# Encoder block on 8 cores: three convolution units moved from the first attention chunk to the second, the convolution rows loaded behind four stores, tanh two steps later

**Profiler page.** One profiled execution on the slowest core, in us unless ns is written; L12 is line 12 of the kernel. 1 busy time (PEld: TensorE's weight loads), 2 busy tenths in 40 slices (PEclk: granted clock), 3 DMA queues, 4 the chain that ended last, 5 costly groups with the idle time before them and its releaser, 6 DMA issues.

```text
span 2878.7 us, 64198 instructions; the slowest of 8 cores (2865.4 to 2878.7 us)
## 1 busy us (share of the span) xinstructions
PE 2493.9 (87%) x19582; PEld 1592.1 (55%) x19582; DVE 1904.9 (66%) x3375; ACT 1877.0 (65%) x2792; POOL 820.4 (28%) x822
## 2 busy tenths in 40 slices
PE   5997988878888889988988998998898998988866
PEld 2443545445565566556655665665665665665544
DVE  3553555547667767767767767767867767768776
ACT  2433555648768768768767767777777777767442
POOL 1333333321133133133132132133133133133242
PEclk9998999989999999999999999999999999999998
DMA  6324433453244344344344344344344344354474
GB/s 163 102 74 69 87 73 85 88 126 105 77 144 135 99 144 138 97 144 130 104 143 127 104 143 122 110 146 128 108 145 129 108 145 128 103 156 140 128 210 143
DMA packets 212166, 349.00 MB, mean 121 GB/s; under 512 B 39776, under 2 KB 105056, under 8 KB 210784
## 3 DMA queue, kind: packets, MB, share of 16 engines
q1 hardware_dynamic: 208672, 319.21, 37.5%
q0 software_dynamic: 3168, 25.69, 5.4%
HBM read 324.36 MB, written 61.34 MB: 134 GB/s over the span
## 4 chain that ended last, share of the span: by engine, by line
PE 52%; DVE 23%; issue 11%; ACT 4%; DMA 4%; POOL 3%; DVEq 1%; SPq 0%; ACTq 0%; POOLq 0%
PE PS L910 10%; PE PS L853 10%; PE PS L841 10%; PE PS L922 6%; PE PS L884 4%; PE PS L897 3%; DVE u L1298 3%; DVE g L1298 2%; PE PS L796 2%; PE PS L798 2%; DVE u L1296 2%; DVE at L1335 2%; PE PS L792 2%; ACT pT L1092 2%; DVE fb L1375 1%
## 5 line engine op out<-in xcount | busy, mean ns | idle before, releaser
L1092 ACT ACTIVATE pT<-PS,tab 128x768 bf16<-128x768 f32 (+1 forms) x1280 | 1099.2, 878 | 238.8 <-PE PS L841 140.3
L910 PE MATMUL PS<-h,w 128*128 128x386 bf16 (+1 forms) x3872 | 781.7, 330 | 68.0 <-DVE fb L1278 28.6
L841 PE MATMUL PS<-qz,kT 128*128 128x384 bf16 (+1 forms) x2816 | 687.7, 327 | 162.4 <-ACT pT L1092 113.5
L853 PE MATMUL PS<-vt,pT 128*128 128x129 bf16 x8192 | 685.8, 222 | 27.3 <-DVE acc L1195 13.9
L853 PEld LDWEIGHTS PS<-vt,pT 128*128 128x128 bf16 x8192 | 576.5, 99 | 216.7 <-issue 51.1
L910 PEld LDWEIGHTS PS<-h,w 128*128 128x128 bf16 x3872 | 383.1, 100 | 330.9 <-issue 111.2
L734 POOL TENSOR_TENSOR u<-g,u 128x384 f32<-128x384 f32 (+1 forms) x242 | 257.3, 1063 | 926.8 <-DVE u L1300 922.2
L922 PE MATMUL PS<-at,wd 128*128 128x384 bf16 (+1 forms) x1936 | 383.0, 323 | 21.8 <-DVE fb L1275 10.5
L841 PEld LDWEIGHTS PS<-qz,kT 128*128 128x128 bf16 x2816 | 218.1, 99 | 219.4 <-issue 203.5
L922 PEld LDWEIGHTS PS<-at,wd 128*128 128x128 bf16 x1936 | 188.2, 98 | 145.1 <-issue 35.5
L1298 DVE SCALAR_TENSOR_TENSOR g<-rg,par,g 128x384 f32<-128x384 f32 (+1 forms) x242 | 177.4, 733 | 115.3 <-ACT g L1033 114.9
(11 more groups left out here) (111 smaller groups left out, 2685.5 us busy)
## 6 DMA issues: line engine op xcount, KB each, us to landing
w<-wup_s SPq DMA_DIRECT2D x484, 256.0 KB, 2.8
wd<-wdn_s SPq DMA_DIRECT2D x176, 352.0 KB, 3.5
w<-wout_s SPq DMA_DIRECT2D x88, 256.0 KB, 2.9
xr<-xT SPq DMA_DIRECT2D x80, 192.0 KB, 3.7
x_s<-mix SPq DMA_DIRECT2D x40, 384.0 KB, 5.2
xt<-xT SPq DMA_DIRECT2D x7, 2048.0 KB, 10.2
xr<-x_s SPq DMA_DIRECT2D x72, 192.0 KB, 2.9
yT<-fb SPq DMA_DIRECT2D x36, 384.0 KB, 3.6
```

The source lines that it names most:

```text
L841: ins = e.matmul(ps[2 * (DN.pos[g] % 2) + m][:, 0:n], kT[h][:, kb * 128:(kb + 1) * 128], qz[f % 4][:, m, 0:n], start=True, stop=True)
L853: ins = e.matmul(ps[4 + m][:, 129 * s:129 * (s + 1)], pT[g % NPT][:, m, s * 128:(s + 1) * 128], vt[:, kb, h, 0:129], start=(ST.first[g] an ...
L910: ins = e.matmul(o[:, 0:nn], w8[r8 % NW8][:, k, :], h2[:, k, 0:nn], start=(k == 0), stop=(k == 7))
L1092: e.activation(pT[g % NPT][:, :, 0:n], sc_pair(g, n), AF.Exp, bias=tcol(col), scale=0.125).then_inc(a_ex, 1)
```

**Old kernel.**

| | before |
|---|---|
| time, median of 3 runs | 2884.83 us (2880.77 to 2886.76) |
| the profiled execution | 2880.31 us, span 2878.7 us |
| spans of the 8 cores | 2865.4 to 2878.7 us |
| mean granted TensorE clock, by core | 0.965 to 0.973 of full speed |
| TensorE busy | 2493.9 us (87%) |
| VectorE busy | 1904.9 us (66%) |
| ScalarE busy | 1877.0 us (65%) |
| GpSimd busy | 820.4 us (28%) |

**Computes.**

```python
def reference(x, ...):                      # x (8, 4096, 1024)
    h = rms_norm(x, g_mix_pre)
    u = h @ w_mix_in                        # 1024 -> 3072
    # B * conv3(C * h_in): 512 channels, then RMSNorm in groups of 64
    y_conv = short_conv_mixer(u[..., :1536], conv_w, g_conv_out)
    # 4 heads x 2 softmaxes of width 64, values of width 128, ALiBi, (p1 - lam * p2) @ v
    y_att = diff_attention(u[..., 1536:], lam, g_subln, lambda_init)
    mix = concatenate([y_conv, y_att]) @ w_mix_out
    x = x + rms_norm(mix, g_mix_post)
    h = rms_norm(x, g_ffn_pre)
    g, v = split(dwconv3(h @ w_up, ffn_conv_w, ffn_conv_b))     # 1024 -> 2 x 2816
    return x + rms_norm((silu(g) * v) @ w_down, g_ffn_post)     # 2816 -> 1024
```

**Change tried.** Three units of the convolution (33, 34, 35) and the B product of unit 32 stand at the head of chunk 1's list and are dealt out with the rest; the special place at step 130 and the hold to step 140 are gone. The load of `ycw` for chunk 0 waits for four stores (units 0, 9, 18, 27, those whose columns chunk 0 needs) and for unit 35's C product, no longer for all 36; its SBUF place moves under `hsb`, and `rs` under `ch`. Tanh goes from 5 steps behind its G product to 7, at most to one before the G product that takes its buffer; `at` follows one step behind tanh, and GpSimd's product goes from 3 to 4 steps behind U. `TAIL_RATE` (units to a step in the tail) goes from 7 to 5. The four lambda vectors come in a tensor of their own, and an identity matrix that nothing uses is dropped.

```diff
-LAG = 5
-TAIL_RATE = 7
+LAG = 7
+TAIL_RATE = 5
+NCARRY = 3
 def window_products(c):
     if c == 0:
-        for i in range(NCONV + 1):
-            if i < NCONV:
-                out += [("H", i, 0), ("C", i, 0)]
-            if 0 < i < NCONV:
+        for i in range(NCONV - NCARRY):
+            out += [("H", i, 0), ("C", i, 0)]
+            if i > 0:
                 out.append(("B", i - 1, 0))
         return out
...
+    if c == 1:
+        for i in range(NCONV - NCARRY, NCONV):
+            out += [("H", i, 0), ("C", i, 0), ("B", i - 1, 0)]
+        out.append(("B", NCONV - 1, 0))
...
 class Dense:
-            turns = [(128 + 2, ("B", NCONV - 1, 0))] if c == 1 else []
-            at, left, count, hold = 0, UNITS[todo[0][0]], 0, 128 + 12 if c == 1 else -1
+            at, left, count, hold = 0, UNITS[todo[0][0]], 0, -1
...
+    rs = [A.alloc("rs12", [128, 388], F32), A.alloc("rs3", [128, 388], F32)]
+    rs.insert(0, rs[0])
+    A.off = OFF_H
+    ycw = A.alloc("ycw", [128, 4, CW], BF16)
     wd = [A.alloc(f"wd{i}", [128, 11, 128], BF16) for i in range(NWD)]
-    ycw = A.alloc("ycw", [128, 4, CW], BF16)
...
+    def tanh_at(b, j):
+        jj = 22 * b + j + NGB
+        s = due("G", b, j) + LAG
+        return s if jj >= 22 * NCH else min(s, due("G", jj // 22, jj % 22) - 1)
...
 def sp_ycw(e):
                 if b == 0:
-                    yield turn_of(NCONV - 1) + 4
-                    for d in d_yo:
-                        e.wait_ge(d, 16 * NCONV // 4)
+                    yield due("C", NCONV - 1, 0) + 2
+                    e.wait_ge(v_d, v_at("C", NCONV - 1, 0))
+                    for fc in range(4):
+                        e.wait_ge(d_yo[NCW * fc % 4], 16 * (NCW * fc // 4 + 1))
                 else:
                     yield due("M", b - 1, 7)
+                    if b == 1:
+                        for d in d_yo:
+                            e.wait_ge(d, 16 * NCONV // 4)
...
 def pool_gu(e):
-                    yield min(due("U", b, j) + 3, at_by(b, j))
+                    yield min(due("U", b, j) + 4, tanh_at(b, j), at_by(b, j))
...
 def act_t(e):
-                    yield due("G", b, j) + LAG
+                    yield tanh_at(b, j)
...
 def dve_at(e):
-                    yield min(due("G", b, j) + LAG + 1, at_by(b, j))
+                    yield min(tanh_at(b, j) + 1, at_by(b, j))
...
 def dve_program(e):
             e.wait_ge(d_par, 16)
-            e.tensor_tensor(lt[:, 0:64], par[:, P_LQ1:P_LQ1 + 64], par[:, P_LK1:P_LK1 + 64], op=ALU.mult).then_inc(v_lt, 1)
-            e.tensor_tensor(lt[:, 64:128], par[:, P_LQ2:P_LQ2 + 64], par[:, P_LK2:P_LK2 + 64], op=ALU.mult).then_inc(v_lt, 1)
-            e.wait_ge(v_lt, 2)
+            e.wait_ge(d_lam, 16)
+            e.tensor_tensor(lt[:, :], lam[:, 0:128], lam[:, 128:256], op=ALU.mult).then_inc(v_lt, 1)
+            e.wait_ge(v_lt, 1)
```

More of the change, by code:

```diff
@@ L21 @@
 P_CW, P_GCONV, P_FW, P_FB = 32, 44, 49, 181
[L22 to L27, removed]
+P_GROW = 225
+NPAR = 353
+CB_OD, CB_B64 = 0, 128
+NCB = 256
 CW = 384
@@ L43, in _chunks, with pack_params @@
     return np.ascontiguousarray(v.reshape(n, 128).T)
-def pack_params(g_mix_pre, conv_w, g_conv_out, lambda_q1, lambda_k1, lambda_q2, lambda_k2,
-                g_subln, g_mix_post, g_ffn_pre, ffn_conv_w, ffn_conv_b, g_ffn_post):
+def pack_params(g_mix_pre, conv_w, g_conv_out, g_subln, g_mix_post, g_ffn_pre, ffn_conv_w, ffn_conv_b, g_ffn_post):
     par = np.zeros((128, NPAR), np.float32)
@@ L63, in pack_params @@
     par[:, P_GROW:P_GROW + 128] = g_subln[0][None, :]
[L64 to L67, removed]
     return par
@@ L72, in const_tables @@
     cb = np.zeros((128, NCB), np.float32)
-    cb[:, CB_ID:CB_ID + 128] = np.eye(128)
     cb[:, CB_OD:CB_OD + 128] = 1.0 / 1024.0
@@ L209, in __init__ @@
                     fresh = at == len(todo) or left == UNITS[todo[at][0]]
[L210 to L216, removed]
                     if count >= target or g < hold or s >= 0 and self.q[g] >= CAP and target - count < 40:
@@ L232, in __init__ @@
                         left = UNITS[todo[at][0]] if at < len(todo) else 0
-            assert at == len(todo) and not turns, (c, at, len(todo), turns)
+            assert at == len(todo) , (c, at, len(todo))
         todo = window_products(NCH)
@@ L287, in build_program @@
     par_d = nc.dram_tensor("par", [128, NPAR], F32, kind="ExternalInput").ap()
+    lam_d = nc.dram_tensor("lam", [128, 256], F32, kind="ExternalInput").ap()
     cb_d = nc.dram_tensor("cb", [128, NCB], BF16, kind="ExternalInput").ap()
@@ L333, in build_program @@
     ch = [A.alloc(f"ch{i}", [128, 458], F32) for i in range(2)]
+    OFF_H = A.off
     hsb = [A.alloc(f"hsb{i}", [128, 458], F32) for i in range(2)]
@@ L351, in build_program @@
     lt = A.alloc("lt", [128, 128], F32)
+    lam = A.alloc("lam", [128, 256], F32)
     A.off = OFF_F
@@ L362, in build_program @@
     A.off = OFF_C
+    rs = [A.alloc("rs12", [128, 388], F32), A.alloc("rs3", [128, 388], F32)]
+    rs.insert(0, rs[0])
+    assert A.off <= OFF_H
+    A.off = OFF_H
+    ycw = A.alloc("ycw", [128, 4, CW], BF16)
     wd = [A.alloc(f"wd{i}", [128, 11, 128], BF16) for i in range(NWD)]
-    ycw = A.alloc("ycw", [128, 4, CW], BF16)
     u0 += [A.alloc(f"u0{i}", [128, 388], F32) for i in (1, 2)]
@@ L367, in build_program @@
         r.append(A.alloc(f"{x}2", [128, 388], F32))
-    rs = [A.alloc("rs12", [128, 388], F32), A.alloc("rs3", [128, 388], F32)]
-    rs.insert(0, rs[0])
     xr = [A.alloc(f"xr{i}", [128, 388], F32) for i in range(NXR)]
-    ident = cbt[:, CB_ID:CB_ID + 128]
     ones_d = cbt[:, CB_OD:CB_OD + 128]
@@ L434, in S @@
             return st.enter_context(nc.semaphore(name))
-        d_par, d_cb, d_tab, d_wout, d_wup, d_wdn = (S(x) for x in ("d_par", "d_cb", "d_tab", "d_wout", "d_wup", "d_wdn"))
+        d_par, d_lam, d_cb, d_tab, d_wout, d_wup, d_wdn = (S(x) for x in ("d_par", "d_lam", "d_cb", "d_tab", "d_wout", "d_wup", "d_wdn"))
         v_lt, v_red, a_le, v_sm, l_one = (S(x) for x in ("v_lt", "v_red", "a_le", "v_sm", "l_one"))
@@ L610, in sp_program @@
             e.dma_start(out=par[:, :], in_=par_d).then_inc(d_par, 16)
+            e.dma_start(out=lam[:, :], in_=lam_d).then_inc(d_lam, 16)
             e.dma_start(out=tab[:, :], in_=tab_d).then_inc(d_tab, 16)
@@ L624, in sp_program @@
             parts = [Feed(f(e)) for f in (sp_qz, sp_ya, sp_yo, sp_ycw, sp_w8, sp_wd, sp_xr, sp_x1, sp_out)]
-            for g in range(ST.n + 200):
+            for g in range(ST.n + 260):
                 for f in parts:
@@ L1454 @@
     par = pack_params(*[np.asarray(a, f32) for a in (
-        g_mix_pre, conv_w, g_conv_out, lambda_q1, lambda_k1, lambda_q2, lambda_k2, g_subln,
-        g_mix_post, g_ffn_pre, ffn_conv_w, ffn_conv_b, g_ffn_post)])
+        g_mix_pre, conv_w, g_conv_out, g_subln, g_mix_post, g_ffn_pre, ffn_conv_w, ffn_conv_b, g_ffn_post)])
+    lam = np.ascontiguousarray(np.broadcast_to(np.concatenate([np.asarray(a, f32)[0] for a in (
+        lambda_q1, lambda_q2, lambda_k1, lambda_k2)])[None, :], (128, 256)))
     cb, tab, absd = const_tables()
@@ L1472 @@
             "w_kvq": w_kvq, "w_cv": w_cv, "w_out": w_out, "w_up": w_up, "w_dn": w_dn,
-            "par": par, "cb": cb, "tab": tab, "absd": absd,
+            "par": par, "lam": lam, "cb": cb, "tab": tab, "absd": absd,
         })
```

**Outcome.** Change in run time: -0.89%.

The changed kernel takes 2858.8 us (median), against 2887.74 us for the kernel before over all its runs; the ratio is 0.9911, with a 95% interval of 0.9893 to 0.9929, or 25.7 us less on 2884.83 (20.5 to 30.9).

A forecast was written before the change was run, and what follows sets the result against it. The prediction took TensorE, busy 87% of the span, to bound the chunks, so only its removed waits win time. It summed 2885 - 14 (turn) - 8 (tanh) = 2863 us, 8 times in 10 between 2842 and 2879.

The forecast's parts named there:

- The step on the wait for `ycw`: Turn from chunk 0 to 1: the first M product's 12.4 us wait for rows `ycw` should go almost whole.
- The step on the size of the turn: Turn from chunk 0 to 1: of 19.2 us TensorE idle some 5 stay; 14 us won, lower clock's share included.
- The step on the work: Chunks 0 and 1: 72 units are moved, not removed, at 0.23 us each, 17 us on either side.
- The step on tanh: ScalarE's tanh: two steps more take most of its 69.8 us wait away; 8 us won, an estimate.
- the strongest way that the prediction named to the other side: Evictions wait for `at`, TensorE's banks free late: 36 us lost against 22 won, 2899 us; slower given 0.09.
- The step on the tail: Tail: order hardly changes, as 5 steps at 7 units and 7 at 5 are the same 35; no time counted.

**Why the prediction was right in its sum, and where its steps missed.**

The forecast was 2863 us (2842 to 2879), from 14 us at the turn between chunk 0 and chunk 1 and 8 us from the later tanh; measured were 2858.8 us, a ratio of 0.9911 (0.9893 to 0.9929).

**The main cause.** The gain is made at the turn: by attention step 282 (the load of `ycw` for chunk 2) the changed kernel is 22.6 us ahead of the old one (mean of 8 cores). With the carried units and their early load alone the kernel took 0.9925 of the old time (0.9898 to 0.9952), with the later tanh and the new tail rate alone 1.001 (0.999 to 1.0029). What stood at the turn was DMA, delayed by casts of w_dn (from float32 to bfloat16, DRAM to DRAM) that GpSimd issues around it. With the old order of the convolution, the early load, and the casts issued some 40 steps earlier, the kernel took 0.9929 (0.991 to 0.9948), and its step 282 comes at 794.5 us, where the carry with the old tanh has it at 792.8 and the old kernel at 816.1. That is the same gain by another way. How the carry gets it is read from the traces. Its transposes land in 2.3 to 8.0 us, in the old kernel in 8.8 to 14.5, as no two casts leave together any more. TensorE has convolution products to do meanwhile. And the last cast, at step 154, comes out at 572 us and not at 607 us (on the slowest core), ahead of the first norm, which the carried products push from step 150 to step 167: VectorE's wait for the residual rows is 3.8 to 5.3 us by core, before 6.2 to 18.4.

**The step on the wait for `ycw`: the largest piece is 12.4 us for which the first M product waits, and with the load behind four old stores it should go.** The wait went in the full change, but the named gate was not what it took. With the load early and the convolution left in place, the kernel took 0.999 of the old time (0.9972 to 1.0008): TensorE then stood 7.2 to 11.7 us at the same product for the transposed attention rows. Two transfers arrived late together, and the profile named only the one that came last. This step failed: it took a releaser for a cause.

**The step on the size of the turn: 14 us won, the lower clock's share included.** Mis-sized: 22.6 us. The windows from 545 to 595 us show the first stall; a second lies behind them, in the norms, where the casts at 597 and 607 us fall on the loads of the residual rows. With the casts moved, 8.1 of the 21.3 us won came behind the M products. What share it has in the changed kernel's 22.6 us was not isolated. The trace before had this stall as TensorE's wait for the exponentials from 590 to 640 us:

```profile
PE PS L841 <- ACT pT L1092: 10.4, 4, 6.2
```

**The step on the work: moved, not removed, 17 us on either side.** Held: TensorE's busy time changed by 5.4 us of 2494.

**The step on tanh: two steps more take most of ScalarE's 69.8 us away, and 8 us come out, called a tenth of both waits.** The wait fell as forecast, to 10.1 us. The 8 us had no working behind them, as a tenth of 69.8 and 61.7 us is 13. From step 282 to 1306 the changed kernel was 5.9 us faster than the old one, and with the later tanh and tail rate alone it was 6.1; but kernels that share the old tanh differ by 3.6 us there, and by the means of all runs some 4 us are the tanh's. On the whole time no gain from it is shown (1.001). Why so little of 130 us of removed waits: the gate product's eviction now waits 97.2 us for `at`, before 36.8, as its buffer is held two steps longer. That is the strongest way that the prediction named to the other side, at a price of 36 us; nothing of that size came. What it took back was not isolated. With the old turn the later tanh also lost 8.2 us by step 282, with the carry 0.7. Why was not isolated; the wait for `ycw` grew by 0.8 us of it, and VectorE's wait for the residual rows from 11.8 to 15.3 us (means of 8 cores).

**The step on the tail: its order hardly changes, as 5 steps at 7 units and 7 at 5 are the same 35.** Failed. The stretch from the last scores product to the end grew from 185.0 to 189.8 us. With the rate put back to 7 it was 186.8 us on one die, against 189.8 on the same cores. The product holds for tanh alone; every other offset in the tail is a number of steps too, and five units to a step make each of them shorter. That this is what costs the 3 us is argued from the code, not shown.

The sum came out near because the errors cancel: 14 + 8 = 22 us forecast, 22.6 + 5.9 - 4.8 = 23.7 us in the profiled runs. That nearness is luck: the turn was sized too small by 8.6 us, and the tail, put at nothing, lost 4.8.

Open: whether the carry needs the load behind four stores (it wasn't tried with a load behind all 36), whether the casts moved alone, with the old load, would do, and how the carry and early casts add up.

**What to carry to other kernels.**

When a transfer is the releaser of a long wait, compare the landing times around it with the median of their kind before anything is built on it: here transposes at 9 to 16 us against 2.3 pointed to another transfer, and moving that one, with an early load beside it, was worth as much as reordering the work. An early load helps only as far as the second-latest gate. In a queue that is ordered by step numbers a DMA issue without a wait isn't paced: look at where the next waiting instruction stands, as everything ahead of it leaves at once.

**What the runs showed of the hardware.**

Casting transfers from DRAM to DRAM on GpSimd's queue delayed transfers of the sync queue. Three transposes of 128x128 landed, over the eight cores, in 2.2 to 4.1 us with no cast near, in 9.3 to 16.3 us behind two casts of 704 KB, and in 20.3 to 28.6 us behind four; between these three runs the edits are to the steps at which the casts, or the products behind them, are placed. The Trainium skill, "DMA: Bandwidth & Descriptors", section "Issuing engines are not separate DMA queues", says that transfers started by ScalarE, the sync engine or GpSimd run on the same 16 DMA engines and interleave. The trace agrees: a different issuing queue gave no shelter, and the DMA share was 0.94 from 560 to 580 us with the early load alone.

TensorE's clock was low around the stall. After 12.37 us idle, the first M product of the kernel before ran four 384-column matmuls in 1.44 us, and from 586.5 us on four like them took 0.81 us. The granted clock has two levels, 1.2 and 2.4 GHz, and its means of 0.73 and 0.79 of full speed, from 565 to 580 and from 580 to 595 us, are mixtures of the two. With the stall gone (the casts early) those products took 0.81 us from the first on, and the clock was 1.00 from 570 to 585 us. From the timeline of the kernel before:

```profile
582.97 1.44 PE L897 MATMUL PS<-ycw,w 128*128 128x384 bf16 x4 [12.37 <-DMA ycw<-yc_s]
...
586.52 0.81 PE L897 MATMUL PS<-ycw,w 128*128 128x384 bf16 x4
```
